# Gate and up products of three feed-forward stages: from 48 wide matmuls a block to seven half products on summed operands

**Trace summary.** The page is one execution under the profiler, slowest core; times in us unless marked ns, Lnnn a source line. Parts: engine busy times, 40 slices in busy tenths (PEclk is TensorE's granted clock), DMA queues, the critical chain, the costliest instruction groups (busy, mean ns, idle before and its releaser), DMA issues.

```text
span 2413.5 us, 41571 instructions
## 1 busy us (share of the span) xinstructions
PE 2347.1 (97%) x17400; PEld 1937.7 (80%) x17400; DVE 1044.3 (43%) x1595; ACT 822.3 (34%) x1214; POOL 809.4 (34%) x403
## 2 busy tenths in 40 slices
PE   8999988889999999999999999999999999999999
PEld 6567777778788888887888888887888888888887
DVE  4566656643243322057643222043677862233032
ACT  4214444422223222235623222132555632222122
POOL 3122332314443444451143444443000033444442
PEclk9999999999999999999999999999999999999999
DMA  7203100013332333341233333233222132333322
GB/s 201 70 9 99 37 4 4 22 57 98 109 97 87 96 98 113 99 132 23 74 92 92 96 96 113 96 96 105 79 62 71 62 95 80 96 96 99 114 94 85
DMA packets 260152, 202.05 MB, mean 84 GB/s; under 512 B 13942, under 2 KB 239837, under 8 KB 259616
## 3 DMA queue, kind: packets, MB, share of 16 engines
q1 hardware_dynamic: 255450, 190.28, 26.6%
q10 hardware_dynamic: 4550, 9.55, 1.1%
HBM read 196.13 MB, written 2.10 MB: 82 GB/s over the span
## 4 chain that ended last, share of the span: by engine, by line
PE 85%; DVE 5%; issue 5%; ACT 2%; POOL 2%; DMA 1%; SPq 0%; DVEq 0%; ACTq 0%; POOLq 0%
PE psum_banks L294 24%; PE psum_banks L296 24%; PE psum_banks L295 24%; PE psum_banks L551 2%; PE psum_banks L1166 1%; PE psum_banks L3000 1%; PE psum_banks L558 1%; PE psum_banks L1943 1%; PE psum_banks L1023 1%; PE psum_banks L2355 1%; PE psum_banks L1148 1%; POOL ple_held_weights_lo L2572 0%; DMA mla_buffer<-const_inv_freq 0%; PE psum_banks L3003 0%; PE psum_banks L2346 0%
## 5 line engine op out<-in xcount | busy, mean ns | idle before, releaser
L273 POOL TENSOR_TENSOR weights_lo<-weight_ring,weights_hi 128x1024 fp32r<-128x1024 f32 x260 | 623.2, 2399 | 963.4 <-ACT weights_hi L262 805.7
L294 PE MATMUL psum_banks<-x_by_channel_hi,weights_hi 128*128 128x512 f32 (+1 forms) x1688 | 653.1, 387 | 3.5 <-DVEq L240 1.3
L296 PE MATMUL psum_banks<-x_by_channel_hi,weights_lo 128*128 128x512 f32 (+1 forms) x1688 | 644.4, 382 | 0.0
L295 PE MATMUL psum_banks<-x_by_channel_lo,weights_hi 128*128 128x512 f32 (+1 forms) x1688 | 643.8, 381 | 0.0
L262 ACT ACTIVATE weights_hi<-weight_ring 128x1024 fp32r<-128x1024 f32 x262 | 277.3, 1058 | 846.7 <-PE psum_banks L296 837.9
L294 PEld LDWEIGHTS psum_banks<-x_by_channel_hi,weights_hi 128*128 128x128 f32 x1688 | 317.7, 188 | 72.1 <-issue 10.3
L296 PEld LDWEIGHTS psum_banks<-x_by_channel_hi,weights_lo 128*128 128x128 f32 x1688 | 317.5, 188 | 62.0
L295 PEld LDWEIGHTS psum_banks<-x_by_channel_lo,weights_hi 128*128 128x128 f32 x1688 | 317.8, 188 | 59.5 <-issue 1.0
L2036 DVE TENSOR_TENSOR hidden_lo<-ffn_buffer,hidden_hi 128x512 f32 (+1 forms) x66 | 122.4, 1855 | 413.6 <-ACT hidden_hi L1999 413.6
L294 PE MATMUL psum_banks<-weights_hi,hidden_hi 128*128 128x512 f32 x480 | 187.4, 390 | 0.8 <-issue 0.8
L296 PE MATMUL psum_banks<-weights_hi,hidden_lo 128*128 128x512 f32 x480 | 187.0, 390 | 0.0
(11 more groups left out here) (499 smaller groups left out, 3630.5 us busy)
## 6 DMA issues: line engine op xcount, KB each, us to landing
weight_ring<-in_ffn_w_in SPq DMA_DIRECT2D x88, 512.0 KB, 3.8
weight_ring<-in_ffn_w_down SPq DMA_DIRECT2D x66, 512.0 KB, 3.4
weight_ring<-in_w_in SPq DMA_DIRECT2D x43, 512.0 KB, 4.1
weight_ring<-in_hgrn_w_in SPq DMA_DIRECT2D x32, 512.0 KB, 4.0
weight_ring<-in_ffn_w_gate SPq DMA_DIRECT2D x22, 512.0 KB, 3.8
weight_ring<-in_ffn_w_up SPq DMA_DIRECT2D x22, 512.0 KB, 3.8
weight_ring<-in_ple_w_gate SPq DMA_DIRECT2D x16, 512.0 KB, 3.4
x_by_token<-in_x SPq DMA_DIRECT2D x8, 512.0 KB, 3.8
```

What stands on the lines that cost most here:

```text
L273: nc.gpsimd.tensor_tensor(wlo[:, j % SPLITS, :], ring[:, j % SLOTS, :], whi[:, j % SPLITS, :].bitcast(F32), ALU.subtract).then_inc(lo_done, 1)
L294: nc.tensor.matmul(bank, lh, rh, start=first, stop=False)
L295: nc.tensor.matmul(bank, lh, rl, start=False, stop=False)
L296: return nc.tensor.matmul(bank, ll, rh, start=False, stop=last)
```

**Timings so far.**

| | us |
|---|---|
| three runs, median | 2413.3 |
| lowest and highest | 2411.41, 2414.04 |
| span of the profiled execution | 2413.5 |
| PE busy | 2347.1 (97%) |
| DVE busy | 1044.3 (43%) |
| ACT busy | 822.3 (34%) |
| POOL busy | 809.4 (34%) |

**Task.**

```python
def layer_norm(x, w, b): ...
ffn = (jax.nn.silu(x @ ffn_w_gate) * (x @ ffn_w_up)) @ ffn_w_down
return layer_norm(DN_ALPHA * x + ffn, ln2_w, ln2_b)
...
def swiglu_ffn(x, w_in, w_down):
    h = x @ w_in
    g, u = h[..., :D_FF], h[..., D_FF:]
    return (jax.nn.silu(g) * u) @ w_down
```

**Modification.** In each hidden stage blocks 3 to 21 (`FIRST` = 3) are computed by one level of Strassen's scheme in Winograd's form. The two by two matrix is made of gate and up on one side, the first and last four channel tiles (`HT`) as inner dimension, and the first and last 256 tokens on the other side. Seven products of 4 channel tiles, each of three matmuls with 256 columns, take the place of eight: 84 matmuls of 256 columns a block for 48 of 512. Products accumulate onto each other in PSUM (`onto`), and three intermediate results are copied out (`keep`) and added (L2375, L2387, L2391).

Per block DVE makes four sums of the weights (L2300, L2307, L2310, L2315) and all low parts: of the four sums (L2319), the two halves of gate (L2335, L2339) and one half of up (L2345). ACT makes the seven high parts. GpSimd has nothing from block 3 on. Per stage DVE also makes the whole x, four sums of x blocks, and their low parts (`x_sums`, L2092).

Only the hidden tiles themselves are kept (`hidden`); high parts get room for six (`HIGHS`), low parts overwrite the tile. So these two are made for tiles 6 to 21 during the down stage (`hidden["high"]`, `hidden["low"]`), and k = 0 of the down stage takes token tiles 2, 3, 0, 1. The loops over blocks are written out on PE, ACT and DVE; the stage gets the key `starts`. Some semaphores are used twice under joined names (`x_second_tile_in_then_ffn_block_products` counts the products of a block).

```diff
+HIGHS = 6
+FIRST = 3
...
+                if hidden and tt == (0 if k else 2):
+                    hidden["ready"](e, k)
...
-                    last = products(PS[:, tile_bank(tt) + h, :], (aT[0][:, k, ts_], aT[1][:, k, ts_]),
+                    last = products(PS[:, tile_bank(tt) + h, :], (aT[0][:, k % HIGHS if hidden else k, ts_], aT[1][:, k, ts_]),
...
-                    for tt in range(TT):
+                    for tt in (2, 3, 0, 1) if hidden and k == 0 else range(TT):
...
+            def x_sums(e, link):
+                v = nc.vector
+                e.wait_ge(ahead["x_low"], ahead["x_low_all"])
+                s1, s2, s3, s4 = xwhole
+                link(v.tensor_tensor(whole, f32(xhi[:, :, :]), f32(xlo[:, :, :]), ALU.add))
+                a11, a12, a21, a22 = (block(whole, r, t_) for t_ in range(2) for r in range(2))
+                v.tensor_tensor(s1, a21, a22, ALU.add).then_inc(sums, 1)
+                v.tensor_tensor(s3, a11, a21, ALU.subtract).then_inc(sums, 1)
+                e.wait_ge(*sum_made("x", 1))
+                v.tensor_tensor(s2, s1, a11, ALU.subtract).then_inc(sums, 1)
+                e.wait_ge(*sum_made("x", 2))
+                v.tensor_tensor(s4, a12, s2, ALU.subtract).then_inc(sums, 1)
...
+            def high(e, k):
+
+                if k == HIGHS:
+                    e.wait_ge(hid_f, t0 + FT)
+                if k >= HIGHS:
+                    e.wait_ge(chunks_done, base + 2 * FT + k - HIGHS + 1)
+                nc.scalar.activation(hhi[:, k % HIGHS, :], hv[:, k, :], ACT.Copy).then_inc(highs, 1)
+
+            def low(e, k):
+
+                e.wait_ge(*high_made("hidden", k))
+                nc.vector.tensor_tensor(hlo[:, k, :], hv[:, k, :], f32(hhi[:, k % HIGHS, :]), ALU.subtract).then_inc(lows, 1)
+
+            def ready(e, k):
+                e.wait_ge(*low_made("hidden", k))
...
+                def keep(n, j, dst, src):
+                    e.wait_ge(*product_made(n, (1, 3, 4)[j]))
+                    e.wait_ge(*product_added(n - 1, (1, 3, 2)[j]))
+                    copy(dst, src, kept)
...
+                for n in range(FIRST, FT):
+                    more = n + 1 < FT
+                    sigmoid(n - 1)
+                    keep(n, 0, first_kept, corner(n, 1, 0))
+                    if n == FIRST:
+                        sum_4_high(n)
+                    if more:
+                        gate_1(n + 1)
+                        sum_4_high(n + 1)
+                        e.wait_ge(*product_made(n, 2))
...
+                def product(out_, w, m, start):
+                    wh, wl = (z.rearrange("p (k c) -> p k c", k=HT) for z in w)
+                    for k in range(HT):
+                        last = products(out_, (wh[:, k, :], wl[:, k, :]), (m[0][:, k, :], m[1][:, k, :]), start and k == 0, k == HT - 1,
+                                        not start)
+                    return last
...
+                for n in range(FIRST, FT):
+                    b = nth_block(n)
+                    e.wait_ge(hid_f, t0 + n - 1)
+                    e.wait_ge(gate_low, gate0 + b + 1)
+                    product(corner(n, 1, 0), GATE_1, raw_x(0, 0), True).then_inc(made, 1)
+                    e.wait_ge(*low_made("gate", n))
+                    product(corner(n, 0, 0), GATE_2, raw_x(1, 0), True).then_inc(made, 1)
+                    e.wait_ge(*low_made(2, n))
+                    e.wait_ge(*product_kept(n, 1))
+                    if n == FIRST:
+                        e.wait_ge(*low_made("x", 2))
+                    product(corner(n, 1, 0), SUM_2, xsums[1], False).then_inc(made, 1)
+                    e.wait_ge(*low_made(1, n))
+                    if n == FIRST:
+                        e.wait_ge(*low_made("x", 1))
+                    product(corner(n, 0, 1), SUM_1, xsums[0], True).then_inc(made, 1)
+                    e.wait_ge(*low_made(3, n))
+                    e.wait_ge(*product_kept(n, 2))
+                    if n == FIRST:
+                        e.wait_ge(*low_made("x", 3))
+                    product(corner(n, 1, 0), SUM_3, xsums[2], False).then_inc(made, 1)
+                    e.wait_ge(lo_done, base + 2 * n + 2)
+                    e.wait_ge(*product_kept(n, 3))
+                    if n == FIRST:
+                        e.wait_ge(*low_made("x", 4))
+                    product(corner(n, 0, 1), UP_2, xsums[3], False).then_inc(made, 1)
+                    e.wait_ge(*low_made(4, n))
+                    e.wait_ge(*product_added(n, 2))
+                    product(corner(n, 1, 0), fourth(n), raw_x(1, 1), False).then_inc(chunks_done, 2)
...
+                def make_sum_1(n):
+                    loaded(e, n, 0)
+                    loaded(e, n, 1)
+                    if n > FIRST:
+                        e.wait_ge(*low_made(1, n - 1))
+                    v.tensor_tensor(t1, raw(n, 1, 0), raw(n, 0, 0), ALU.subtract).then_inc(sums, 1)
...
+                for n in range(FIRST, FT):
+                    more = n + 1 < FT
+                    if n == FIRST:
+                        make_sum_4(n)
+                        lower_up_2(n)
+                    if more:
+                        make_sum_1(n + 1)
+                        make_sum_2(n + 1)
+                        if n == FIRST:
+                            lower_4(n)
+                        make_sum_4(n + 1)
+                    gated(n - 1)
+                    e.wait_ge(*product_made(n, 2))
+                    e.wait_ge(*product_kept(n, 1))
+                    v.tensor_tensor(corner(n, 0, 0), corner(n, 0, 0), first_kept, ALU.add).then_inc(added, 1)
+                    if more:
+                        lower_4(n + 1)
+                        lower_gate_1(n + 1)
+                        lower_gate_2(n + 1)
+                        lower_2(n + 1)
+                        lower_1(n + 1)
+                    else:
+                        for k in range(3):
+                            low(e, k)
+                    e.wait_ge(*product_made(n, 5))
+                    e.wait_ge(*product_kept(n, 3))
+                    v.tensor_tensor(corner(n, 1, 1), corner(n, 1, 0), fifth_kept, ALU.add).then_inc(added, 1)
+                    if more:
+                        make_sum_3(n + 1)
+                    e.wait_ge(*product_made(n, 6))
+                    v.tensor_tensor(corner(n, 0, 1), corner(n, 0, 1), second_kept, ALU.add).then_inc(added, 1)
+                    if more:
+                        lower_3(n + 1)
+                        lower_up_2(n + 1)
+                    else:
+                        for k in range(3, HIGHS):
+                            low(e, k)
+                gated(FT - 1)
...
+            def pool(e):
+                e.wait_ge(lo_done, base + 2 * FT)
+
+            parts.append(dict(sp=sp, act=act, pe=pe, dve=dve, head=ahead["low"], pool=pool, chunks=base + 2 * FIRST, end=base + 2 * FT,
+                              starts=True))
```

327 lines of the change are left out of this document (255 added, 72 removed).

**After the run.** The kernel now needs 1.6% less time.

The changed kernel takes 2373.8 us (median; 2373.2 to 2374.4) where the kernel before takes 2413.7: 0.9838 of it, with a 95% interval of 0.9824 to 0.9852. That is 39.9 us less. The profiled execution spans 2371.0 us.

What follows compares the result with a forecast made beforehand. The prediction took TensorE's matmuls to bound the kernel: 3 stages x (16.7 us saved by blocks - 4.0 us waited at the start) = 38 us off 2413.5 gave 2375 us, with a range of 2360 to 2404.

Steps and rivals of the forecast that it cites:

- TensorE's part: Hidden-stage blocks: 84 matmuls of 256 columns take 10.0 us a block, saving 0.88 each, 16.7 us a stage.
- The rival with half the old pace: Hidden-stage 256-column matmuls take 0.1133 us each, 9.52 a block, so DVE's 9.85 bounds: 2367 us; chance 13%.
- DVE's list: DVE's 16 instructions a hidden block, with waits, take 9.85 us, just under PE's 10.0.
- dependent steps: Three DVE instructions a block (L2307, L2315, L2293) start 0.80 us after the one they need, adding 0.6 us.
- The chain L2310, ACT, L2319: In each block a sum, its high part on ACT, then its low part: 1.38 us, 0.94 filled, 0.44 waited.
- both slower rivals: Hidden-stage DVE: hand-overs of 0.16 us, not 0.03 (2389 us, 17%); or instructions at full durations (2421 us, 12%).
- The round through product 6 and product 7: Tightest PE-DVE round between blocks: DVE needs 9.1 us plus about 0.3 waiting, within 10.0, 0.6 to spare.
- Low parts without GpSimd: DVE's low parts in the hidden stage take 0.69 us from block 3 on, instead of 1.86 on average.
- The start: PE waits in block 3 ahead of products 1, 5 and 7: 1.2, 2.0 and 0.8 us, 4.0 a stage.
- The x sums: Ahead of the hidden blocks, DVE's sums of x run from 709.85 to 724, before the sigmoid at 726.10.
- Down stage: The 16 high and 16 low parts moved there, one of each per 5.44 us of PE, cost nothing.
- The sum: Over three hidden stages, 3 x (16.7 - 4.0) = 38 us saved, giving 2375 us.

Runs made afterwards that it cites:

- dve_plus_one: The changed kernel with one more, unused, DVE instruction of 512 columns in each of blocks 4 to 21: 2393.9 us.
- copy_first: The changed kernel with ACT's copy of product 3's result moved ahead of the high part of block 4's fourth sum, block 3 only: 2375.1 us.
- three_early: The changed kernel with three x-sum low parts ahead of the hidden stage's first DVE multiplication, one of them before the stage boundary: 2364.4 us.

**Why the prediction was right, point by point.**

- **TensorE's part.** 10.0 us a block from 256-column matmuls in another place; 9.98 measured. A block saves 0.90, 19 of them 17.1 us a stage (16.7 predicted). The rival with half the old pace (0.1133) is out: 0.1188 where TensorE never waits. The Trainium skill's formula of N/2.4 + 2.5 ns for an isolated matmul ("TensorE: Matmul & The Clock Gate", Back-to-back issue gap) gives 0.109 and 0.216 us for the two sizes; the trace has 0.119 and 0.227, some 0.01 more for each matmul of this kernel's kind, whatever its size.
- **DVE's list.** 9.85 us predicted, 9.71 measured. The term that was too large is the one of the dependent steps: two of the three take 0.72 and 0.73, not 0.80 (0.15 us together). The chain L2310, ACT, L2319 took the 1.38 us of the prediction. Neighbours at 0.60 and a hand-over of 0.04 us (ACT ended at 744.97 + 0.63, DVE began at 745.64) put both slower rivals out. dve_plus_one shows what would have come of them: 10.31 us a block is 2394.
- **The round through product 6 and product 7.** 0.6 us to spare predicted; the addition that began at 803.36 ended at 803.78 and product 7 began at 804.45, 0.15 of which a hand-over takes (743.92 + 0.43 to 744.50): 0.5.
- **Low parts without GpSimd** take 0.69 us, as the earlier trace rows had it. ACT and the loads cost nothing: no wait for a load shows. DVE waited for ACT at two places, the chain above and the low part of sum 1 (0.27 us, which the prediction had allowed for as "about 0.3 waiting for a high part").
- **The start.** 1.2, 2.0 and 0.8 us predicted, 1.17, 1.70 and 0.75 measured, 3.6 in all, or 3.9 with the slower second matmul behind each wait, where 4.0 was predicted. The sizes were nearly right, the cause of the middle one was not: the step "product 5 waits for an ACT copy that stands behind the high part of block 4's fourth sum" names the place where the time shows. copy_first took it away and the time stayed; the price is that of one DVE list, 21.3 us from the first multiplication to product 7, which waits for L2387 at its end. The sum did not hang on this step, since the prediction let product 7 wait for L2387 as well.
- **The x sums** were done 11.3 us behind the last low part of x (which ended at 706.20, the sums at 717.53), where the estimate had 14.2 (709.85 to 724), for GpSimd held up one of them and not two; in the 5.65 us that DVE then stood idle lay the room that three_early uses, and that the prediction had not looked at.
- **Down stage.** "Nothing" holds: its first matmul comes 0.42 us late before and after. The low parts take 2.47 us where one is held up by GpSimd, not 1.9, but each has 5.44. From its first matmul to the first one behind its transposes it took 110.6 us before (943.10 to 1053.70) and 110.4 after (926.06 to 1036.46).
- **`starts`**, "at most 0.26" and left out, gave 0.16 us a stage: the first 512-column matmul of block 2 starts 0.38 us behind the one ahead of it, 0.54 before.
- **The sum.** 3 x (17.1 - 3.9 + 0.16) = 40.1 us; 38.1 predicted, 39.9 by the medians. The 2.0 us are 0.4 a stage by the blocks, 0.1 by the start and 0.16 by `starts`. All are small beside the forecast, and none is luck of terms that cancel. A slip of the working changes nothing here: by the prediction's own bounds (10.05 a block, 5 us at the start) the slow end of its forecast is 2381, not 2383.

**What to carry to other kernels.**

Before an engine's work is taken for the bound of a start, add up each engine's list from the last common event to the event that others wait for: the wait that a trace shows at one instruction may be the tail of another engine's list, and moving that instruction only moves the wait. To shorten such a list, use idle time ahead of it, but look on which side of a stage's boundary the idle time lies and who else waits at that boundary. When a second engine is filled to within 3% of the first (9.71 of 9.98 us), each instruction added to it costs, beyond what is spare, its distance to its neighbour, and one of half the width already shows (10.04 us a block).

A bracket names the event that came last, and not always one that was waited for. Before a wait is charged to a change, look at the same place in the kernel before.
